# Stick-breaking attention: running products of sigmoids in place of softplus sums by matmuls

**Profile.** How to read it: one execution, slowest core, us unless ns; L and a number is a source line. 1 busy time by engine, 2 the same in 40 slices (tenths; PEclk the granted TensorE clock), 3 DMA queues, 4 the chain that set the end, 5 groups by cost and what they waited for, 6 DMA issues and landing times.

```text
span 2478.8 us, 34352 instructions
## 1 busy us (share of the span) xinstructions
PE 2398.4 (97%) x14154; PEld 1943.1 (78%) x14154; DVE 988.1 (40%) x1557; ACT 636.5 (26%) x1303; POOL 1500.4 (61%) x1391
## 2 busy tenths in 40 slices
PE   8999999999999998999999999999798999999998
PEld 7887778888888886568888877666686787888887
DVE  3547663551251401435404345875532325211114
ACT  2224673020020114832101113355542211110010
POOL 7666767586685765338749748560122765665763
PEclk9999999999999999999999999999897999999999
DMA  5321114232232222113223213030000332332321
GB/s 167 93 85 43 52 53 152 93 111 95 84 111 94 94 94 82 31 34 120 102 68 119 102 54 111 27 110 18 2 4 23 103 102 77 111 94 85 106 84 65
DMA packets 106448, 201.78 MB, mean 81 GB/s; under 512 B 9546, under 2 KB 14644, under 8 KB 106292
## 3 DMA queue, kind: packets, MB, share of 16 engines
q1 hardware_dynamic: 101620, 189.36, 23.7%
q10 hardware_dynamic: 4672, 10.23, 1.3%
HBM read 194.71 MB, written 2.10 MB: 79 GB/s over the span
## 4 chain that ended last, share of the span: by engine, by line
PE 74%; DVE 5%; POOL 3%; ACT 2%; issue 1%; ACTq 0%; DVEq 0%; POOLq 0%
PE psum L160 31%; PE psum L304 25%; PE psum L162 4%; PE psum L242 3%; POOL weight_split_ring L446 2%; PE psum L1536 1%; PE psum L1544 1%; PE psum L204 1%; PE psum L1563 1%; DVE big L2129 1%; POOL weight_split_ring L443 1%; DVE best L2128 1%; PE psum L2370 0%; PE psum L2441 0%; PE psum L2417 0%
## 5 line engine op out<-in xcount | busy, mean ns | idle before, releaser
L446 POOL TENSOR_TENSOR weight_split_ring<-weight_ring,weight_split_ring 128x512 fp32r<-128x512 f32 (+3 forms) x732 | 962.0, 1335 | 30.5
L160 PE MATMUL psum<-x_split,weight_split_ring 128*128 128x512 f32 x4128 | 970.2, 393 | 3.9 <-POOL weight_split_ring L446 2.4
L160 PEld LDWEIGHTS psum<-x_split,weight_split_ring 128*128 128x128 f32 x4128 | 766.1, 187 | 175.7 <-issue 10.5
L443 POOL TENSOR_SCALAR weight_split_ring<-weight_ring 128x1024 fp32r<-128x1024 f32 (+3 forms) x366 | 394.0, 1076 | 588.7 <-PE psum L304 284.4
L304 PE MATMUL psum<-weight_split_ring,hidden_split 128*128 128x512 f32 x2256 | 514.1, 389 | 0.0
L304 PEld LDWEIGHTS psum<-weight_split_ring,hidden_split 128*128 128x128 f32 x2256 | 423.1, 188 | 87.4
L162 PE MATMUL psum<-weight_split_ring,x_split 128*128 128x512 f32 x864 | 217.9, 400 | 0.3 <-ACT big L1943 0.3
L162 PEld LDWEIGHTS psum<-weight_split_ring,x_split 128*128 128x128 f32 x864 | 156.4, 188 | 37.9 <-issue 7.2
L762 DVE TENSOR_TENSOR big<-big 128x512 f32<-128x512 f32 x64 | 87.0, 1360 | 176.9 <-ACT big L747 176.9
L747 ACT ACTIVATE big<-psum 128x512 f32<-128x512 f32 x64 | 38.3, 599 | 429.7 <-PE psum L160 372.6
L545 DVE SCALAR_TENSOR_TENSOR residual<-residual,psum 128x512 f32<-128x512 f32 x48 | 32.7, 682 | 218.3 <-PE psum L304 218.2
(11 more groups left out here) (361 smaller groups left out, 2552.6 us busy)
## 6 DMA issues: line engine op xcount, KB each, us to landing
weight_ring<-in_mlp_w SPq DMA_DIRECT2D x128, 512.0 KB, 3.6
weight_ring<-in_w_in SPq DMA_DIRECT2D x92, 512.0 KB, 3.6
weight_ring<-in_w_ffn_in SPq DMA_DIRECT2D x40, 512.0 KB, 3.5
weight_ring<-in_w_out SPq DMA_DIRECT2D x24, 512.0 KB, 3.6
weight_ring<-in_w_ffn_out SPq DMA_DIRECT2D x22, 512.0 KB, 3.6
weight_ring<-in_sb_w_q SPq DMA_DIRECT2D x8, 512.0 KB, 3.5
weight_ring<-in_sb_w_k SPq DMA_DIRECT2D x8, 512.0 KB, 3.5
weight_ring<-in_sb_w_v SPq DMA_DIRECT2D x8, 512.0 KB, 3.5
```

The source lines that it names most:

```text
L160: mm = pe.matmul(out, wp[:, k, m * P:m * P + rows], xp, start=first, stop=last)
L443: pool.tensor_scalar(part.high[:, 0:nk, 0:n], raw, 1.0, 0.0, ALU.mult, ALU.add).then_inc(self.high_made, 1)
L446: low = pool.tensor_tensor(part.low[:, k, 0:n], raw[:, k, :], part.high[:, k, 0:n].bitcast(F32), ALU.subtract)
```

**Old kernel.**

| | us |
|---|---|
| median of 3 timed runs | 2487.58 |
| lowest and highest | 2479.2, 2488.55 |
| span of the profiled execution | 2478.8 |
| PE busy over the span | 2398.4 (97%) |
| POOL busy | 1500.4 (61%) |
| DVE busy | 988.1 (40%) |
| ACT busy | 636.5 (26%) |
| PE busy from 966 to 1090 us | 115.53 of 124.00 |
| ACT busy in the same stretch | 94.65 |
| DVE busy in the same stretch | 45.66 |
| POOL busy in the same stretch | 43.30 |

**Computes.**

```python
def stick_breaking_attention(u, w_q, k, v, w_o):
    """o_t = sum_{s<t} beta_ts prod_{s<j<t}(1-beta_tj) v_s, beta = sigmoid(q.k/sqrt(d))."""
    b, l, _ = u.shape
    q = (u @ w_q).reshape(b, l, SB_HEADS, SB_HEAD_DIM).transpose(0, 2, 1, 3) * (SB_HEAD_DIM ** -0.5)
    ...
    diag_mask = idx[None, :] < idx[:, None]
    later = (idx[:, None] > idx[None, :]).astype(jnp.float32)
    ...
        def step(carry, inp, qi=qi):
            acc, o = carry
            kj, vj, is_diag = inp
            z = jnp.einsum("bhqd,bhkd->bhqk", qi, kj).astype(jnp.float32)
            valid = jnp.logical_or(jnp.logical_not(is_diag), diag_mask)
            lo = jnp.where(valid, jax.nn.log_sigmoid(-z), 0.0)
            after = jnp.einsum("bhqj,js->bhqs", lo, later) + acc[..., None]
            logw = jnp.where(valid, z + lo + after, -jnp.inf)
            o = o + jnp.einsum("bhqk,bhkd->bhqd", jnp.exp(logw).astype(vj.dtype), vj).astype(jnp.float32)
            acc = acc + jnp.sum(lo, axis=-1)
            return (acc, o), None
    ...
    return o @ w_o
```

**Modification.** A unit is now one block of 128 queries of a pair of heads, with queries on partitions and all keys up to the block's own along the free axis: 128, 256, 384 or 512 columns for each head. TensorE makes the logits and adds a large negative mask on the diagonal block. ScalarE takes sigmoids of the logits and of their negatives. VectorE runs a product scan over the negatives' sigmoids from the last key backwards, and multiplies. TensorE transposes the weights block by block, ScalarE copies them to SBUF, and TensorE multiplies by v. GpSimd has nothing in this phase, and two constants (`neg_ones`, `neg_lower`) and the steps that made them are gone. Of the removed helpers only the use is shown.

```diff
+    s_mask = kit.sem("sb_mask_ready")
     s_z = kit.sem("sb_logits_ready")
-    s_sw = [kit.sem(f"sb_other_half_landed{n}") for n in range(2)]
-    s_soft = kit.sem("sb_last_abs_then_exp_then_ln_ready")
-    s_lo = kit.sem("sb_softplus_ready")
-    s_t = kit.sem("sb_later_blocks_summed")
-    s_x = kit.sem("sb_exponent_ready")
-    s_w = kit.sem("sb_weights_raw")
-    s_cut = kit.sem("sb_weights_ready")
+    s_k = kit.sem("sb_keep_ready")
+    s_b = kit.sem("sb_break_ready")
+    s_w = kit.sem("sb_weights_ready")
+    s_t = kit.sem("sb_weights_transposed")
+    s_c = kit.sem("sb_weights_copied")
     s_o = kit.sem("sb_out_ready")
     s_oh = kit.sem("sb_out_high_ready")
     s_of = kit.sem("sb_out_read")
...
+    PAIRS = SB_HEADS // 2
+    UNITS = [(p, i) for p in range(PAIRS) for i in (range(NT) if p == 0 else reversed(range(NT)))]
+    U = len(UNITS)
+    LOGITS, TURNED, OUT = (0, 2), 4, 6
+    def rows(s):
+        return slice(s * 64, s * 64 + 64)
+    def block(b):
+        return slice(b * P, (b + 1) * P)
+    def width(u):
+        return (UNITS[u][1] + 1) * P
+    def logit_banks(u):
+        return kit.psum[:, LOGITS[u % 2]:LOGITS[u % 2] + 2, 0:width(u)]
+    def keep(u):
+        return m.keep[:, u % 3, :, 0:width(u)]
+    def weights(u):
+        return m.broken[:, u % 3, :, 0:width(u)]
+    def turned(u):
+        return m.wT[:, u % 2, :, 0:width(u)]
     def tensor(pe):
-        def logits(h):
-            for n, (_, _, _, blocks) in enumerate(SPANS):
-                if h >= 2:
-                    pe.wait_ge(s_w, NS * (h - 2) + n + 1)
-                    if n == 0:
-                        pe.wait_ge(s_sw[(h // 2) % 2], 32 * ((h // 2 + 1) // 2))
-                for b in blocks:
-                    if h >= 2 and b >= 1:
-                        k, q = other_k(h, b), other_q(h, b)
-                    else:
-                        k, q = m.kF[rows(h), h // 2, b * P:(b + 1) * P], m.qF[rows(h), h // 2, b * P:]
-                    mm = pe.matmul(bank(h, b), k, q, start=(b != 3), stop=True, skip_group_check=True)
-                mm.then_inc(s_z, 1)
-        def exponents(h):
-            for n, (_, _, _, blocks) in enumerate(SPANS):
-                pe.wait_ge(s_lo, NS * h + n + 1)
-                for b in blocks:
-                    mm = pe.matmul(bank(h, b), m.neg_lower[:, :], packed(m.sp, h, b),
-                                   start=False, stop=True, skip_group_check=True)
-                    if b == 2:
-                        mm = pe.matmul(bank(h, 2, 3 * P), m.neg_ones[:, :], packed(m.sp, h, 3),
-                                       start=False, stop=True, skip_group_check=True)
-                    elif b < 2:
-                        pe.wait_ge(s_t, 2 * h + 2 - b)
-                        mm = pe.matmul(bank(h, b, (b + 1) * P), m.neg_ones[:, :], later(h, b),
-                                       start=False, stop=True, skip_group_check=True)
-                mm.then_inc(s_x, 1)
-        def out(p):
-            if p >= 2:
+        def logits(u):
+            p, i = UNITS[u]
+            if u >= 2:
+                pe.wait_ge(s_b, u - 1)
+            for s in range(2):
+                pe.matmul(logit_banks(u)[:, s], m.qF[rows(s), p, block(i)], m.kF[rows(s), p, 0:width(u)],
+                          start=True, stop=False, skip_group_check=True)
+            if u == 0:
+                pe.wait_ge(s_mask, 1)
+            for s in range(2):
+                mm = pe.matmul(logit_banks(u)[:, s, block(i)], m.ident_r, m.past_mask, start=False, stop=True,
+                               skip_group_check=True)
+            mm.then_inc(s_z, 1)
+        def turn(u):
+            pe.wait_ge(s_w, u + 1)
+            if u >= 1:
+                pe.wait_ge(s_c, u)
+            for s in range(2):
+                for b in range(UNITS[u][1] + 1):
+                    mm = pe.transpose(kit.psum[:, TURNED + s, block(b)], weights(u)[:, s, block(b)], m.ident[:, :])
+            mm.then_inc(s_t, 1)
+        def out(u):
+            p, i = UNITS[u]
+            pe.wait_ge(s_c, u + 1)
+            if p >= 2 and u % NT == 0:
                 pe.wait_ge(s_of, p - 1)
-            pe.wait_ge(s_cut, 2 * p + 2)
-            for b in range(NT):
-                for h in (2 * p, 2 * p + 1):
-                    mm = pe.matmul(kit.psum[rows(h), 6 + p % 2, b * P:], m.vTok[:, b, h * 64:(h + 1) * 64], weights(h, b),
-                                   start=(b == 0), stop=(b == NT - 1), skip_group_check=True)
+            for b in range(i + 1):
+                for s in range(2):
+                    h = 2 * p + s
+                    mm = pe.matmul(kit.psum[rows(s), OUT + p % 2, block(i)], m.vTok[:, b, h * 64:(h + 1) * 64],
+                                   turned(u)[:, s, block(b)], start=(b == 0), stop=(b == i), skip_group_check=True)
             mm.then_inc(s_o, 1)
         logits(0)
-        for h in range(SB_HEADS + 2):
-            if h + 1 < SB_HEADS:
-                logits(h + 1)
-            if h >= 3 and h % 2 == 1:
-                out((h - 3) // 2)
-            if h < SB_HEADS:
-                exponents(h)
+        for u in range(U + 2):
+            if u + 1 < U:
+                logits(u + 1)
+            if 1 <= u <= U:
+                turn(u - 1)
+            if u >= 2:
+                out(u - 2)
     def scalar(act):
-        act.preload_act_table_set("natural_log_exp_and_others")
-        def copy_halves(p):
-            if p >= 3:
-                act.wait_ge(s_z, NS * (2 * p - 2))
-            for g in range(2):
-                act.dma_start(m.swap[rows(g + 1), p % 2], m.qkF[rows(g), :, p, P:]).then_inc(s_sw[p % 2], 16)
-        def ln(h):
-            for n, (bk, c, w, _) in enumerate(SPANS):
-                act.wait_ge(s_z, NS * h + n + 1)
-                if h >= 2 and n == 0:
-                    act.wait_ge(s_x, NS * (h - 1))
-                ins = act.activation(m.sp[:, h % 2, c:c + w], kit.psum[:, 3 * (h % 2) + bk, 0:w], ACT.Abs)
-            ins.then_inc(s_soft, 1)
-            act.wait_ge(s_soft, 3 * h + 1)
-            t = m.sp[:, h % 2, :]
-            act.activation(t, t, ACT.Exp, scale=-1.0).then_inc(s_soft, 1)
-            act.wait_ge(s_soft, 3 * h + 2)
-            act.activation(t, t, ACT.Ln, bias=m.one).then_inc(s_soft, 1)
-        copy_halves(1)
-        copy_halves(2)
-        ln(0)
-        for h in range(SB_HEADS + 2):
-            if h + 1 < SB_HEADS:
-                ln(h + 1)
-            if h % 2 == 0 and 2 <= h <= SB_HEADS - 6:
-                copy_halves(h // 2 + 2)
-            if h >= 3 and h % 2 == 1:
-                p = (h - 3) // 2
-                act.wait_ge(s_o, p + 1)
-                act.activation(m.xin.high[:, p, :], kit.psum[:, 6 + p % 2, :], ACT.Copy).then_inc(s_oh, 1)
-            if h < SB_HEADS:
-                if h >= 3:
-                    act.wait_ge(s_o, (h - 3) // 2 + 1)
-                for n, (bk, c, w, _) in enumerate(SPANS):
-                    act.wait_ge(s_x, NS * h + n + 1)
-                    act.activation(m.wt[:, h % 3, c:c + w], kit.psum[:, 3 * (h % 2) + bk, 0:w], ACT.Exp)\
-                       .then_inc(s_w, 1)
+        act.preload_act_table_set("sigmoid_and_others")
+        def sigmoids(u):
+            act.wait_ge(s_z, u + 1)
+            act.activation(keep(u), logit_banks(u), ACT.Sigmoid, scale=-1.0).then_inc(s_k, 1)
+            act.activation(weights(u), logit_banks(u), ACT.Sigmoid).then_inc(s_b, 1)
+        def copy(u):
+            act.wait_ge(s_t, u + 1)
+            if u >= 2:
+                act.wait_ge(s_o, u - 1)
+            act.activation(turned(u), kit.psum[:, TURNED:TURNED + 2, 0:width(u)], ACT.Copy).then_inc(s_c, 1)
+        def high(p):
+            act.wait_ge(s_o, NT * (p + 1))
+            act.activation(m.xin.high[:, p, :], kit.psum[:, OUT + p % 2, :], ACT.Copy).then_inc(s_oh, 1)
+        for u in range(U + 3):
+            if u < U:
+                sigmoids(u)
+            if 2 <= u < U + 2:
+                copy(u - 2)
+            if u >= 6 and u % NT == 2:
+                high(u // NT - 1)
     def vector(dve):
         step = kit.vector_chain(dve)
-        def softplus(h):
-            dve.wait_ge(s_soft, 3 * h + 3)
-            for n, (bk, c, w, _) in enumerate(SPANS):
-                sp = m.sp[:, h % 2, c:c + w]
-                step.mark(dve.scalar_tensor_tensor(out=sp, in0=kit.psum[:, 3 * (h % 2) + bk, 0:w], scalar=0.0, in1=sp,
-                                                   op0=ALU.max, op1=ALU.add))
-                if n >= 1:
-                    cut(h, n - 1, 1)
-            cut(h, NS - 1, 0)
-        def cut(h, n, newer):
-            dve.wait_ge(kit.vector_step, step.n - newer)
-            own = own_queries(m.sp, h, n)
-            dve.tensor_tensor(own, own, across(m.upper_strict[:, :], own.shape[1]), ALU.mult).then_inc(s_lo, 1)
+        def breaks(u):
+            dve.wait_ge(s_k, u + 1)
+            n = width(u)
+            for s in range(2):
```

(103 more changed lines are left out.)

**Estimate beforehand.** VectorE was to bound the attention stage at 10.0 us a pair, 80 us; 14 us of waits and 6 us of filling and draining made about 100 us, 18 less than now: 2469 us, range 2455 to 2487.

**Outcome.** Faster: a run takes 1.2% less time than it did.

The change makes the kernel faster: 2452.64 us median of four runs (2449.2 to 2456.86) against 2483.64 us for the kernel before (2479.2 to 2488.55), 31.0 us less. A fourth run of the kernel before (2479.71 us) lowered its median from the 2487.58 us of the first three. The ratio is 0.9878, with a 95% interval of 0.9865 to 0.9891.

What follows compares the result with a forecast made beforehand.

Steps and rivals of the forecast that it cites:

- the wait of 1.7 us: Attention stage, VectorE ahead of the widest unit: chain of about 5 us against 3.1 us of work, adding 14 us in all.
- busy on TensorE for 98% of its middle: Old attention stage, 117.8 us or 14.7 us a pair: TensorE was read as busy 98% of its middle.
- VectorE becomes the bound, at 10.0 us a pair: New attention stage: scans 5.9 us, products 3.2, low half 0.6 and waits 0.3 a pair, 80 us in all.
- the 0.3 put in for waits: New attention stage: 0.3 us a pair for waits within VectorE's sum of 10.0 us.
- ScalarE at 9.6 us a pair, close behind: New attention stage: three passes over 2560 columns at 9.0 us, plus 0.6 for the high half, a pair.
- TensorE at 8 us a pair: New attention stage: 20 transposes at 2.2 us, and with logits, mask and output an estimated 8 us a pair.
- Filling and draining at 6 us: Ends of the new attention stage: 6 us added beyond the eight pairs.
- TensorE's clock, the way to the slower side: Attention stage: a clock staying at half means 16 us a pair, stage 134 us, total 2504; slower had chance 0.11.

**Why the prediction was wrong.**

The direction was right and the size too small: 2469 us with a range of 2455 to 2487 was forecast, from a base of 2487.58, and 2452.64 us was measured, under the range. The attention stage was forecast at about 100 us and took 90.7. The step that failed is the wait of 1.7 us that was added to each pair of heads for the chain through TensorE and ScalarE: it measured 0.86 us. Of the 16.4 us between forecast and measurement 8.9 lie in the stage, of which this wait makes about 7; 3.9 are the base, which a fourth run lowered to 2483.64; and 3.6 stay open.

**The main cause of the gain.** The change takes work from TensorE and from ScalarE at once, in a stage that TensorE held with ScalarE close behind. A pair of heads, of which the stage has eight, took 13.71 us. TensorE's own work was 13.2 us of it, which is the pace that was left when the Ln pass was taken out and TensorE ran without a gap, and ScalarE was busy 11.7 us. The change cuts TensorE to 9.5 to 9.9 us a pair (no products with triangles and ones; transposes in their place) and ScalarE to 8.2 (busy 49.41 of 65.00 us; three passes over the logits, and no Abs, Exp and Ln in SBUF). A pair now takes 10.79 us. That both had to go is shown by leaving work out of the old kernel. Without the products over later keys, which is TensorE's work alone, the stage fell from 117.8 to 113.5 us: at the full clock a pair took 12.40 us, with ScalarE busy 11.43, and 14.05 us once the granted clock had fallen to 0.88. Without the Ln pass, ScalarE's work alone, the stage took 115.5 us. Without both it took 97.0 us (2461.8 us in all against 2482.2): 20.8 us together, where the single cuts make 6.6 (by the medians, 20.4 and 10.4). With GpSimd's work left out of the old stage the kernel took 2481.32 us against 2483.93 and a pair 13.71 us as before, so GpSimd did not hold the old stage.

**The stage before was called busy on TensorE for 98% of its middle.** That is so, and TensorE's own work was nearly all of a pair, but the forecast did not say that ScalarE stood right behind: cutting TensorE's columns alone gave 4.3 us. The forecast did not suffer, since it summed the new stage on its own, but the argument would have misjudged a change to TensorE alone. The Trainium skill, in "Perfetto Trace Analysis", section "Identifying the Most-Contended Engine", warns that matmul busy share is not a good measure of how near TensorE is to its peak. The trace of the kernel after agrees: from 968 to 976 us TensorE was busy 8.00 of 8.00 us while its granted clock was 0.50.

**VectorE becomes the bound, at 10.0 us a pair.** This held for the new stage, though not by much. Of the 10.79 us, VectorE waited 0.86 ahead of its widest scan and was occupied 9.93. That the sum came out within 0.1 us is in part luck: from start to start the scans took 6.3 us and not 5.9, the products 3.0 and not 3.2, the low half of the output 0.7 and not 0.6, and the 0.3 put in for waits was not needed. With one of the two scans of each unit left out, some 3 us of VectorE's work a pair, the pair fell only to 10.10 us. The 2.1 ns a column that the forecast took for a scan could not be read from scans of 128 columns alone, the one width it had; the kernel after gives it, since 408 ns for 128 columns and 1212 ns for 512 are 2.1 ns a column.

**ScalarE at 9.6 us a pair, close behind.** It was busy 8.2 us. The sum went by passes of 512 columns at 599 ns, while a pass over both heads of the widest unit, 1024 columns, takes 1.02 us. This changed nothing in the total, as ScalarE did not set the pace.

**TensorE at 8 us a pair.** This was too low. From start to start, where TensorE does not wait, its instructions take about 9.5 us a pair (transposes 2.25, output 2.8, logits 2.95, masks 1.5), and with VectorE relieved of a scan TensorE is busy 98% of a pair of 10.10 us, 9.9 us. In the sum the error cost nothing, only because VectorE's time was longer still; relieving VectorE of half its scans gained no more than 0.7 us a pair, as TensorE then stood in the way.

**A wait of 1.7 us a pair ahead of the widest unit.** The mechanism was right: VectorE waits for turn, output, logits and sigmoid, one after the other. (The turn in that chain is that of the 384 wide unit three back and the output that of the 512 wide unit four back, not two back and one before that.) The size was double: 0.86 us was measured. The chain was put at 4.9 us and took 4.5 with its hand-overs. Its output was put at 1.8 us and took 1.02 us; the forecast gives no working for 1.8, and the old kernel's 2.30 us for the output products of a pair, 2560 columns, would make 0.92 us for the 1024 columns here. Against that the mask (0.39 us) was left out of the chain, an error that went the other way. And VectorE had 3.6 us of work to cover the chain and not 3.1, since the low half of the output of the pair before (0.69 us) falls in that gap. Both together make about 7 us of the miss over eight pairs. Another order did not take the wait away: with units 512, 128, 384 and 256 wide in place of 512, 384, 256 and 128, it broke up into several waits and the stage took 92.8 us.

**Filling and draining at 6 us.** What the stage took beyond its eight pairs was 4.4 us, 1.6 less. That closes the stage: eight pairs of 11.7 us and 6 us were 99.6 us as summed; less 6.7 for the wait (0.84 us a pair), 0.6 for VectorE's time (9.93 in place of 10.0) and 1.6 for the ends, it is 90.7.

**TensorE's clock, the way to the slower side.** The forecast feared a clock that stays at half. It did not come to that. The granted clock was 0.50 from 968 to 976 us, at the start of the stage, and then 1.00 throughout its middle, where TensorE was busy 94%. The danger was real, though: with only the products over later keys left out of the old kernel, TensorE worked less, the granted clock fell to 0.89 over the stage, and output products of 2.30 us took 3.89.

**What lies outside the stage.** The forecast put all of the outcome in the stage. The medians differ by 31.0 us and the stages by 27.1. The kernel before gave 2479.2, 2479.71, 2487.58 and 2488.55 us, and the kernel after 2449.2, 2449.22, 2456.05 and 2456.86; setting the low pair against the low pair and the high against the high gives 30 and 32 us. The profiled executions were a low one before (2479.2 us) and the high one after (2456.86 us). From the end of the stage to the end of the kernel they need 1394.4 us before and 1397.8 after, so their spans differ by only 23.7 us. No run here pins down what the some 4 us between the medians and the stages are. That stays open.

**What to carry to other kernels.**

Before pricing a change by the busiest engine alone, look for a second one close behind it. Here TensorE was busy 98% and ScalarE 85%; taking 13 us of busy time from TensorE alone gave 4.3 us of the stage, since ScalarE and then a lower clock took the rest, and a change that cut both gave far more than the sum of the two. When the new bound is forecast, sum every engine's work per unit from start-to-start distances in the trace, not only that of the favourite, and for a wait sum both sides: the chain with every instruction in it, and all the work that covers it. Here VectorE (9.9 us), TensorE (9.5 us) and the chain through both (10.8 us) ended within 1.3 us of each other. Reordering the units of unequal width moved such a wait and did not remove it in the one other order that was run.

**What the runs showed of the hardware.**

A product scan on VectorE costs about twice an elementwise product per column. From the 128 and 512 column scans (408 and 1212 ns) the slope is 2.1 ns a column; from the products of 254 and 1022 columns (424 and 1223 ns) it is 1.04 ns. For one- and two-source operations such as the product, the Trainium skill ("Vector Engine (DVE) Microarchitecture Reference", section "Measured stream behaviour on trn2") gives 1.04 ns a column and some 75 ns an instruction, an estimate of 1.14 us for 1022 columns. The trace agrees: from the start of that product to the start of the next scan it is 1.14 us (1004.09 to 1005.23 us). The reversed read and the broadcast second operand cost next to nothing: a scan of 128 columns took 408 ns here, and a forward multiply-add scan without a broadcast operand 398 ns elsewhere in the old kernel.

On ScalarE a sigmoid from PSUM costs what a copy does: 1024 ns and 1031 ns for 1024 columns. And taking work away from TensorE can be paid back in its clock: the old stage without its products over later keys had the clock at 0.89, and the 16 output products of a pair took 3.89 us, while with the Ln pass gone as well, and TensorE busy again, the clock was 1.00 in the middle of the stage and they took 2.31.
